# Gathering an expert's token rows slot by feature, then turning them on TensorE

**Trace summary.** How to read it: one execution, slowest core, us unless ns; L and a number is a source line. 1 busy time by engine, 2 the same in 40 slices (tenths; PEclk the granted TensorE clock), 3 DMA queues, 4 the chain that set the end, 5 groups by cost and what they waited for, 6 DMA issues and landing times.

```text
span 2513.8 us, 35808 instructions
## 1 busy us (share of the span) xinstructions
PE 2472.4 (98%) x13086; PEld 2092.3 (83%) x13086; DVE 1905.7 (76%) x2267; ACT 1460.0 (58%) x1741; POOL 91.7 (4%) x141
## 2 busy tenths in 40 slices
PE   8999999999999999999999999999999999999997
PEld 8787889999987788888788978888888888888886
DVE  6667876555577776456798468989898989898988
ACT  3455343444445353333544457777777787878786
POOL 0000000000010000010110000000000000000000
PEclk9999999999999999999999999999999999999999
DMA  7556766566568753453798359999999999999995
GB/s 244 166 185 221 252 233 193 171 155 156 149 161 270 252 206 97 102 60 48 281 373 305 117 183 352 349 354 352 356 349 354 349 356 350 355 351 354 349 355 216
DMA packets 289125, 633.34 MB, mean 252 GB/s; under 512 B 10843, under 2 KB 72310, under 8 KB 288705
## 3 DMA queue, kind: packets, MB, share of 16 engines
q1 hardware_dynamic: 268512, 556.83, 63.0%
q0 software_dynamic: 20512, 75.11, 12.0%
HBM read 630.75 MB, written 1.14 MB: 251 GB/s over the span
## 4 chain that ended last, share of the span: by engine, by line
PE 93%; DVE 4%; ACT 1%; issue 1%; DMA 1%; DVEq 0%; SPq 0%; ACTq 0%
PE ps L716 28%; PE ps L718 27%; PE ps L717 27%; PE ps L863 1%; PE ps L1522 1%; DVE w_lo L2166 1%; PE ps L740 1%; PE ps L1353 1%; ACT w_hi L1605 1%; PE ps L1095 1%; PE ps L1110 1%; PE ps L1115 1%; PE ps L1390 1%; PE ps L1374 1%; PE ps L950 1%
## 5 line engine op out<-in xcount | busy, mean ns | idle before, releaser
L2166 DVE TENSOR_TENSOR w_lo<-raw,w_hi 128x1024 fp32r<-128x1024 f32 x722 | 873.7, 1224 | 480.8 <-ACT w_hi L1605 456.7
L1605 ACT ACTIVATE w_hi<-raw 128x1024 fp32r<-128x1024 f32 x722 | 755.3, 1059 | 681.7 <-PE ps L718 669.6
L716 PE MATMUL ps<-w_hi,x_hi 128*128 128x512 f32 (+1 forms) x1936 | 742.7, 384 | 5.6 <-DVE x_lo L2183 3.1
L718 PE MATMUL ps<-w_hi,x_lo 128*128 128x512 f32 (+1 forms) x1936 | 725.6, 375 | 0.0
L717 PE MATMUL ps<-w_lo,x_hi 128*128 128x512 f32 (+1 forms) x1936 | 725.2, 375 | 0.0
L716 PEld LDWEIGHTS ps<-w_hi,x_hi 128*128 128x128 f32 x1936 | 365.8, 189 | 88.5 <-issue 17.1
L718 PEld LDWEIGHTS ps<-w_hi,x_lo 128*128 128x128 f32 x1936 | 365.5, 189 | 66.7
L2166 DVE TENSOR_TENSOR w_lo<-big,w_hi 128x1024 fp32r<-128x1024 f32 x336 | 404.3, 1223 | 19.7
L717 PEld LDWEIGHTS ps<-w_lo,x_hi 128*128 128x128 f32 x1936 | 366.1, 189 | 60.9 <-issue 1.0
L1605 ACT ACTIVATE w_hi<-big 128x1024 fp32r<-128x1024 f32 x336 | 357.8, 1065 | 94.4 <-PE ps L718 94.2
L716 PE MATMUL ps<-w_hi,h_hi 128*128 128x512 f32 x760 | 297.2, 391 | 1.1
(11 more groups left out here) (399 smaller groups left out, 2218.2 us busy)
## 6 DMA issues: line engine op xcount, KB each, us to landing
raw<-in_moe_w SPq DMA_DIRECT2D x170, 1024.0 KB, 5.2
big<-in_moe_w SPq DMA_DIRECT2D x168, 1024.0 KB, 5.3
big<-in_w_ada POOLq DMA_DIRECT2D x48, 1024.0 KB, 7.5
raw<-in_ffn_w_up SPq DMA_DIRECT2D x44, 1024.0 KB, 5.3
raw<-in_attn_w_in SPq DMA_DIRECT2D x36, 1024.0 KB, 5.0
raw<-in_ffn_w SPq DMA_DIRECT2D x33, 1024.0 KB, 7.4
raw<-in_ret_w_in SPq DMA_DIRECT2D x24, 1024.0 KB, 5.1
raw<-in_ffn_w_down SPq DMA_DIRECT2D x22, 1024.0 KB, 5.0
```

The costliest lines, as they stand in the source:

```text
L716: mm(dst, lhs[0], rhs[0], start=start, stop=False)
L718: return mm(dst, lhs[1], rhs[0], start=False, stop=stop)
L1605: nc.scalar.activation(w_hi[:, m % SPLIT, :], raw(SLOT_OF[b])[:, h * HALF:(h + 1) * HALF], ACT.Copy).then_inc(hi_ready, 1)
L2166: V.tensor_tensor(w_lo[:, m % SPLIT, :], raw(SLOT_OF[b])[:, h * HALF:(h + 1) * HALF], w_hi[:, m % SPLIT, :].bitcast(F32), ALU.subtract).th ...
```

**Timings so far.**

| what | value |
|---|---|
| time, median of 3 runs | 2511.08 us (2509.52 to 2512.75) |
| profiled execution: time, span | 2515.61 us, 2513.8 us |
| TensorE busy, whole span; 1600 to 2400 us | 98%; 99.86 to 100 us of every 100 |
| VectorE busy, ScalarE busy, same stretch | 89 to 91 us, 79 to 80 us of every 100 |
| granted TensorE clock, same stretch | 1.00 |
| DMA share and rate, same stretch | 0.96 to 0.99, 347 to 360 GB/s |
| load queue's waits, same stretch | all 267 on VectorE's w_lo, 612.0 us |
| gather matmuls, L1522 | 288 in all: 9 times 16 for each part, 1 of the 9 ahead of the loop |
| split into low parts, L2166 | 1224 ns each, weights 128x1024 |
| start of the high gather in two items running | 2258.47 and 2383.47 us |

**Reference program.**

```python
def moe_swiglu(h, w_router, b_router, w1, w3, w2):
    logits = (h @ w_router).astype(jnp.float32) + b_router.astype(jnp.float32)
    top_val, top_idx = lax.top_k(logits, TOP_K)
    top_w = jax.nn.softmax(top_val, axis=-1)
    gate = jnp.einsum('blk,blke->ble', top_w,
                      jax.nn.one_hot(top_idx, N_EXPERTS, dtype=jnp.float32)).astype(h.dtype)
    out = jnp.zeros_like(h)
    for e in range(N_EXPERTS):
        out = out + gate[..., e:e + 1] * swiglu(h, w1[e], w3[e], w2[e])
    return out
```

**Patch.** The first gather, ahead of the loop, stays as it was. Inside the loop the high step now takes `m_sel` as the stationary operand and streams the token rows 512 wide, high and low part into the same sum, so that banks 0 and 1 hold the full float32 rows slot by feature. ScalarE saves them to `m_g[0]`. The low step is eight transposes of these rows, saved to `m_g[1]`. At the end of the item `x_hi` is a copy of `m_g[1]`, and `x_lo` is `m_g[1]` less `x_hi`.

```diff
@@ -1514,7 +1514,7 @@
             mm(ps[:, 4, 16:24], ones, m1, start=False, stop=True).then_inc(routed, 1)
             token_rows(1, x_lo)
 
-            def gather(part, nth, bank=0):
+            def gather(part, bank):
 
                 src = (m_tok_hi, m_tok_lo)[part]
                 for k in range(KD):
@@ -1540,9 +1540,9 @@
 
             pe.wait_ge(m_tok_saved, 6)
             pe.wait_ge(sel_ready, 1)
-            gather(0, 1)
+            gather(0, 0)
             pe.wait_ge(m_tok_saved, 8)
-            gather(1, 1, bank=6)
+            gather(1, 6)
             pe.wait_ge(yc_ready, 1)
             for bank in (2, 3, 5):
                 mm(ps[:, bank, :], m_zero[:, 0:P], m_zero, start=True, stop=False)
@@ -1557,12 +1557,19 @@
 
                     pe.wait_ge(sel_ready, e + 2)
                     pe.wait_ge(yc_ready, e + 1)
-                    gather(0, e + 2)
+                    for half in range(2):
+                        c = slice(half * BANK, half * BANK + BANK)
+                        for t in range(TT):
+                            mm(ps[:, half, :], m_sel[:, t, :], m_tok_hi[:, t, c], start=t == 0, stop=False)
+                            last = mm(ps[:, half, :], m_sel[:, t, :], m_tok_lo[:, t, c], start=False, stop=t == TT - 1)
+                    last.then_inc(gathered, 1)
 
                 def next_low():
 
                     pe.wait_ge(m_g_saved, e * 2 + 3)
-                    gather(1, e + 2)
+                    for k in range(KD):
+                        last = nc.tensor.transpose(psf[:, k * P:(k + 1) * P], m_g[:, 0, k, :], ident)
+                    last.then_inc(gathered, 1)
 
                 def turned_slots():
 
@@ -2090,8 +2097,8 @@
 
             def item_high(nth):
 
-                act.wait_ge(m_g_saved, 2 * nth - 1)
-                nc.scalar.activation(x_hi[:, :, 0:P], m_g[:, 0, :, :], ACT.Copy).then_inc(m_x_high, 1)
+                act.wait_ge(m_g_saved, 2 * nth)
+                nc.scalar.activation(x_hi[:, :, 0:P], m_g[:, 1, :, :], ACT.Copy).then_inc(m_x_high, 1)
 
             act.wait_ge(gathered, 1)
             nc.scalar.activation(x_hi[:, :, 0:P], psf[:, 0:2 * BANK].rearrange("p (k s) -> p k s", k=KD), ACT.Copy
@@ -3050,8 +3057,9 @@
 
             def item_low(nth):
 
-                dve.wait_ge(m_g_saved, 2 * nth)
-                V.tensor_copy(x_lo[:, :, 0:P], m_g[:, 1, :, :]).then_inc(m_x_cut, 1)
+                dve.wait_ge(m_x_high, nth)
+                V.tensor_tensor(x_lo[:, :, 0:P], m_g[:, 1, :, :], x_hi[:, :, 0:P].bitcast(F32), ALU.subtract
+                                ).then_inc(m_x_cut, 1)
 
             with dve.Fori(0, count) as e:
                 at = At(None, e)
```

**After the run.** Change in run time: -0.29%.

The changed kernel took 2504.61 us, the median of 15 runs (2501.8 to 2508.68), and the kernel before 2512.58 us beside it (15 runs, 2507.71 to 2514.28). The ratio is 0.9971, 95% interval 0.9963 to 0.9978, that is 5.5 to 9.3 us less. The profiled execution took 2506.48 us, with a span of 2504.6 us.

The account below looks back on a forecast made before the run. The prediction took TensorE to bound the expert loop: 0.85 us saved less 0.08 us lost, net 0.77 to 0.9 us a pass over 8 passes, so 2511.1 - 6.7 = 2504.4 us, range 2500.5 to 2510.

Parts of the forecast that it names:

- TensorE bounds the loop, so its time comes off the end: Expert loop: TensorE is busy without a break, so time taken out comes off the end while other engines stay ahead.
- The wide gather loses 0.08 us a pass: High gather: 8 products 512 wide take about 1.82 us where 16 products 128 wide took 1.74 us.
- Eight transposes take 0.89 us, so the low step saves 0.85 us: Low gather: 8 float32 transposes, priced from four at some 0.45 us, replace 1.74 us of products; about 0.85 us saved.
- The longer end of the item fits in VectorE's idle time: End of item: subtraction (1.22 us) replaces cast (0.68 us); the extra 0.54 us fits VectorE's 1.91 us idle, counted as nothing.
- Eight passes give 6 to 7 us, 2504.4 us in all: Whole loop: net 0.77 to 0.9 us a pass over 8 passes; 2511.1 - 6.7 = 2504.4 us.
- The other side: ScalarE and VectorE, which split the weights ahead of TensorE, fall behind and stall it: Split pipeline: TensorE stalls about 1.5 us a pass, 8 passes at +0.7 us, giving 2517 us; slower given 0.07.

**Why the prediction was right.**

The main cause of the measured outcome is the low step of the loop, the second of the two gather steps in a pass: eight float32 transposes hold TensorE for 0.79 us where sixteen products 128 wide held it for 1.73 us, and TensorE is the limit of the loop. In such a row one transpose costs 0.10 us and one product 0.11 us, so the saving is that there are half as many. With the transposes put in alone the kernel took 2503.08 us against 2511.37 us before (ratio 0.997, interval 0.9961 to 0.998), as much as the whole change gave (2504.61 against 2512.58 us). A pass of the loop became 0.83 us shorter with the transposes alone, 0.10 us longer with the wide gather alone, and stayed with the new end of the item alone; that is 0.73 us less in sum, and the whole change gave 0.78 us. The other 0.05 us was not traced to a step.

- *TensorE bounds the loop, so its time comes off the end.* Held. With most of the gather left out, TensorE's two steps shrank by 1.80 us a pass beyond the change, and the pass by 1.82 us, from 124.23 to 122.41 us. The Trainium skill, "Trainium Kernel Development and Optimization", in its note on reading a trace, calls matmul busy time a bad measure of closeness to the roofline and prefers the share of peak arithmetic (MFU) and the busy share of weight loads. By the second of these the loop of the changed kernel stands at 82% (653.13 of 800 us). The question here was whether another engine waits close behind TensorE, and that is read from the run with most of the gather left out: for the 1.8 us a pass that it freed, none did.
- *The wide gather loses 0.08 us a pass.* Held: the step itself went from 1.74 to 1.82 us, and with the wide gather put in alone the pass grew by 0.10 us (125.01 to 125.11 us) and the kernel stayed where it was (ratio 1.0, interval 0.999 to 1.001). A product 512 wide holds TensorE for 0.23 us, one 128 wide for 0.11 us (1.74 / 16), so half as many products, four times as wide, cost slightly more. The Trainium skill, "TensorE: Matmul & The Clock Gate", in its section on the back-to-back issue gap, gives about 131 ns a product 512 wide and 81 ns at 128 for a stream of weight loads and products. By these figures an estimate is 1.05 us for the eight and 1.30 us for the sixteen, and the wide form would have been a gain. The traces here say otherwise, and they decide.
- *Eight transposes take 0.89 us, so the low step saves 0.85 us.* The sum held, in part by luck. The prediction doubled the price of four transposes in the same loop: 0.35 us, and 0.09 us by which the product behind them runs longer. Measured, eight take 0.79 us, more than twice 0.35, while the product behind them runs longer once and not twice (0.47 us instead of 0.39, 0.08 us); the two misses nearly cancel, 0.87 against 0.89 us. Against the old step, the new one takes 0.94 us less, and the 60 products behind it take 13.73 us instead of 13.66 us (mean of seven passes, from one step's end to the next transposes), 0.07 us back: 0.87 us saved. With the transposes alone the pass shows 0.83 us. In the records one transpose lasts 272 ns, but eight of them in a row overlap and cost 0.10 us each, not 0.27. The Trainium skill, "TensorE: Matmul & The Clock Gate", in its part on the transpose by TensorE, gives about 275 ns for one 128x128 transpose in the context of a kernel. The 272 ns of the single records here agree.
- *The longer end of the item fits in VectorE's idle time.* Held: with that part put in alone (a subtraction of 1.21 us in place of a cast of 0.68 us) the pass stayed at 125.01 us, and VectorE's idle time before the next split shrank from 1.91 to 1.38 us.
- *Eight passes give 6 to 7 us, 2504.4 us in all.* The loop gives 8 times 0.78, 6.2 us, the lower end. That is what the prediction's own terms give, 0.85 less 0.08 us a pass; it names no term for the upper end of 0.9 us a pass, and the 6.7 us in its sum lies between the two. The medians differ by 8.0 us, with an interval of 5.5 to 9.3 us that holds the 6.2; against the 25 further runs of the kernel before they differ by 6.8 us, so the 1.8 us above 6.2 is not told from the spread of the runs. That the forecast of 2504.4 us met 2504.61 us to 0.2 us is luck: it started from 2511.08 us (3 runs), 1.5 us under the 2512.58 us measured beside the change, and took off 1.3 us less than the medians differ by.
- *The other side: ScalarE and VectorE, which split the weights ahead of TensorE, fall behind and stall it.* It did not happen: over 1600 to 2400 us TensorE was busy for 798.99 us of the 800 after the change, as before (799.00 us), and still for 798.45 us with most of the gather left out.

**What to carry to other kernels.**

Price a TensorE step by the distance from its first start to the next step's first start, in the loop where it stands; durations of single records overstate it, by nearly three times for these transposes (272 ns against 0.10 us). When a change bundles a saving with a cost, price each step by itself: here the transposes saved 0.83 us a pass, and the wide gather, which looks like the tidier use of the array, lost 0.10 us. That loss is the price of the saving: one round of transposes can stand in for the second gather because the wide gather sums the high and the low part into full rows, and the kernel with the transposes alone leaves the low part out. Before counting on freed time, look for the engine that idles behind the one that is full, and for how much.

**What the runs showed that I had not expected.**

With most of the gather left out, the one float32 transpose that was kept held TensorE for 0.35 us, as long as four in a row did in the loop of the kernel before (2262.99 to 2263.34), while eight took 0.79 us. Why the first four cost no more than one was not tried.

The spans of the two profiled executions differ by 9.2 us, but 2.9 us of that is there at the first high step of the loop (1508.38 and 1505.50 us), and the code that runs ahead of the loop is the same. With only the end of the item changed, that step starts at 1500.91 us, and the span is 2506.3 us though its pass is as long as before. The windows view over 1000 to 1250 us shows a mean granted clock below 1 there, first the kernel before, then the one with only the end of the item changed:

```profile
1000.00:1250.00 250.00, 244.75 (x1367) 204.42 (x1366) 146.36 (x258) 104.94 (x187) 26.21 (x40) 0.94 0.52 114
```

```profile
1000.00:1250.00 250.00, 243.45 (x1404) 204.38 (x1403) 153.71 (x265) 107.79 (x190) 26.85 (x41) 0.98 0.55 126
```

In the loop the clock is 1.00 in both. So one pair of spans cannot size a change of 6 us here, while the length of a pass, within 0.05 us of its mean in every trace, can. That the lower clock accounts for all of the spread ahead of the loop was not shown.
